# Eight modulation blocks in places of their own, and the convolution's norm inside the first attention

## The chip, the cores and the metric

The kernel runs on one core of a Trainium2 chip. The metric is the device time of one launch in microseconds (us). One core has TensorE (PE, matrix products), VectorE (DVE), ScalarE (ACT), GpSimd (POOL) and SyncE (SP, whose queue issues most transfers).

## The reference

Two transformer layers over 128 context tokens and 256 latent tokens, width 1024, all in 32-bit floats. The part that this case touches is the start of layer 0:

```python
def run_layer(l, x, cond, shared, mix_p, ffn_p, ctx):
    m = jax.nn.silu(cond) @ ada_w + ada_b
    sh1, sc1, g1, sh2, sc2, g2 = jnp.split(m[:, None, :], 6, axis=-1)
    h = rms_norm(x, n1_g) * (1.0 + sc1) + sh1
    o, state = mixer_even(h, mix_p, ctx)
    x = x + g1 * o
...
def conformer_conv(u, dw_w, dw_b, ln_g, ln_b):
    a, b = jnp.split(u, 2, axis=-1)
    g = a * jax.nn.sigmoid(b)
    y = depthwise convolution of g, 31 taps, 512 channels
    y = layer_norm(y + dw_b, ln_g, ln_b)
    return jax.nn.silu(y)
...
def mixer_even(h, p, ctx):
    z = h @ w_in
    u, q, k, v = jnp.split(z, EVEN_SPLITS, axis=-1)
    conv = conformer_conv(u, dw_w, dw_b, ln_g, ln_b)
    a = attend(q, k_all, v_all)          # 8 heads, after per-head norm and rotary
    return jnp.concatenate([conv, a], axis=-1) @ w_out, state
```

## The kernel before

The 384 tokens are three tiles of 128 (NT = 3). Every weight matrix product is split: the 32-bit operand x is a rounded part (Wh, hTh) and a rest (Wl, hTl), and PE does three products of such parts for one. Weights come in units of up to 1 MB. A unit lands in one of three places of `raw` (RING = 3), ACT casts it to Wh and DVE subtracts to get Wl (`split_to`, lines 1039 and 2057); each of Wh and Wl has three places too.

The modulation m of a layer comes from 24 blocks of 256 columns of ada_w, 1 MB each, which take turns with the units in the same ring; the list `order` fixes the sequence. For a block PE multiplies the condition vectors by the landed rows (`aside_product`, 16 small products, line 1583), ACT copies the rows out (`aside_out`), and PE spreads them over the partitions (`front_spread`, line 1758, and `aside_spread`). The first eight blocks (FRONT = 8) hold the shift and scale of the first norm, and nothing of the input projection can start without them: features 2p and 2p + 1 of the normed, turned input hT need blocks 2p and 2p + 1. PE turns the features (line 1527), ACT applies scale and shift (`front_features`, line 1100), DVE makes hTh and hTl. The first convolution unit's products are made feature by feature (`conv_products`, k = 0 to 7, lines 1773 to 1775); in the kernel before, k = 0 to 3 stand in PE's program ahead of block 7's product. The input projection has seven units: two of the convolution, three of q, k and v, two of the convolution.

SP issues block and unit loads in the sequence of `order`, each after a wait for the last user of its place. POOL issues the transfers of the gains, of the caches and of the gate biases. Four channel groups of the convolution have 31 taps each: three groups by an ACT multiplication (`tap`, line 1138) and a POOL addition (line 935), the fourth by DVE alone.

The first attention, `attend(0)`, has 24 steps s (three tiles by eight heads). Scores of two steps are made together; DVE takes the row minimum, ACT the exponential, PE turns the probabilities one step later, DVE copies them (PT), and PE multiplies by the values two steps later, where it also does a block of the modulation, to step 21. ACT and DVE make taps of the convolution between their parts of the steps. Behind the attention the last tile of its result is turned (`o_transpose`), split by ACT and DVE, and the convolution gets its layer norm: `average(0)` (PE, line 1696) makes the mean of the four groups, DVE subtracts it and squares, `average(1)` makes the variance, ACT takes the root, DVE the reciprocal, and ACT applies Silu. The output projection has four units: ou and ou + 1 take the attention's half of the inputs (`out_part(0, 0)` and `out_part(1, 0)`), ou + 2 and ou + 3 the convolution's.

The order on each engine is the program's, written out by hand; semaphores count up and an engine waits for a value.

## Time and profile before

| | |
|---|---|
| time, median of 3 runs | 1410.58 us (1409.72 to 1410.68) |
| time of the profiled execution | 1410.37 us |
| its span, first to last instruction | 1408.5 us |
| mean granted clock of TensorE | 0.932 |
| PE busy | 1280.5 us, 91% of the span |
| DVE, ACT, POOL busy | 896.6, 758.0, 293.4 us |
| moved by transfers | 277.67 MB, 197 GB/s on the mean |

The profile is one execution. The profiled time is 1.9 us longer than the span, and lies 0.2 us from the median. Lines are those of the kernel before. A row of the timeline gives the start, the time from start to end, engine, line, what is written from what, and in brackets the idle time before it with what ended that. "x16" counts instructions that were merged into a row.

### The profile page before, as it was taken

What the parts mean: (1) busy time and instruction counts of PE and PEld (TensorE: products, weight loads), DVE (VectorE), ACT (ScalarE), POOL (GpSimd) and SP (SyncE); (2) the same over time, 40 slices, a digit from 0 to 9 for tenths busy, and PEclk for the clock granted to TensorE, in tenths of its full rate; (3) what the DMA queues carried; (4) which work ended last, traced back from release to release, by engine and by line L of the source; (5) the groups of instructions that cost most, each with busy time, mean ns of one, the idle gap of its engine ahead of it and who ended that gap; (6) DMA issues with size and microseconds to landing.
All of it is one profiled execution on the core that took longest, in us unless ns stands there. A gap on an engine that the chain in (4) does not pass through costs nothing.

```text
span 1408.5 us, 19755 instructions
## 1 busy us (share of the span) xinstructions
PE 1280.5 (91%) x7731; PEld 1125.5 (80%) x7731; DVE 896.6 (64%) x1149; ACT 758.0 (54%) x1098; POOL 293.4 (21%) x248
## 2 busy tenths in 40 slices
PE   5896899899999998987968898999999999999895
PEld 3794567799899987984656697889989989889793
DVE  1448756453433345665575524889789789799776
ACT  3467664542323225323355324677777877777673
POOL 0368850100110012000023021011312303213113
PEclk9997899999999998995986796999999999999998
DMA  9842993153443354421921121699899899899882
GB/s 311 238 134 88 303 331 122 59 165 98 143 147 106 98 170 136 125 70 62 333 64 61 31 83 47 224 332 336 263 347 322 277 337 327 277 340 319 285 294 79
DMA packets 178361, 277.67 MB, mean 197 GB/s; under 512 B 7121, under 2 KB 105193, under 8 KB 178265
## 3 DMA queue, kind: packets, MB, share of 16 engines
q1 hardware_dynamic: 176040, 269.87, 57.8%
q0 software_dynamic: 2224, 6.49, 1.7%
q8 instruction: 64, 1.05, 0.3%
q14 instruction: 33, 0.26, 0.1%
HBM read 274.02 MB, written 2.31 MB: 196 GB/s over the span
## 4 chain that ended last, share of the span: by engine, by line
PE 75%; DVE 10%; issue 8%; ACT 4%; DMA 2%; POOL 1%; SPq 1%; DVEq 0%; ACTq 0%; POOLq 0%
PE psB L1994 5%; PE psB L1996 5%; PE psB L1995 5%; PE psB L1497 4%; PE psB L1499 4%; PE psB L1498 4%; PE psA L1994 4%; PE psA L1996 4%; PE psA L1995 4%; PE psB L1583 3%; PE psB L1638 2%; PE psB L1733 2%; PE psB L1732 2%; PE psB L1734 2%; PE psA L1618 2%
## 5 line engine op out<-in xcount | busy, mean ns | idle before, releaser
L2619 DVE TENSOR_TENSOR Wl<-raw,Wh 128x1408 fp32r<-128x1408 f32 (+2 forms) x144 | 247.1, 1739 | 57.5 <-ACT Wh L1397 56.7
L2057 DVE TENSOR_TENSOR Wl<-raw,Wh 128x2048 fp32r<-128x2048 f32 (+4 forms) x64 | 133.9, 2097 | 141.6 <-ACT Wh L1039 141.2
L1397 ACT CAST Wh<-raw 128x1408 fp32r<-128x1408 f32 (+2 forms) x144 | 197.0, 1375 | 27.5 <-PE psA L1996 14.5
L1039 ACT CAST Wh<-raw 128x2048 fp32r<-128x2048 f32 (+4 forms) x64 | 109.9, 1724 | 116.4 <-PE psB L1734 64.2
L1994 PE MATMUL psA<-Wh,hTh 128*128 128x352 f32 x360 | 118.3, 329 | 0.7 <-ACT hTl L1403 0.7
L1996 PE MATMUL psA<-Wh,hTl 128*128 128x352 f32 x360 | 116.7, 324 | 0.0
L1995 PE MATMUL psA<-Wl,hTh 128*128 128x352 f32 x360 | 116.1, 323 | 0.0
L935 POOL TENSOR_TENSOR yc<-yc,work 128x414 f32<-128x414 f32 x90 | 101.1, 1145 | 52.8 <-ACT work L1138 50.2
L1497 PE MATMUL psB<-Wh,hTh 128*128 128x256 f32 (+2 forms) x356 | 104.2, 293 | 7.8 <-DVE Wl L2057 2.0
L1498 PE MATMUL psB<-Wl,hTh 128*128 128x256 f32 (+2 forms) x356 | 103.6, 291 | 0.0
L1499 PE MATMUL psB<-Wh,hTl 128*128 128x256 f32 (+2 forms) x356 | 103.6, 291 | 0.0
L1006 POOL TENSOR_TENSOR scr<-scr,work 128x512 f32<-128x512 f32 x9 | 11.7, 1299 | 386.3 <-ACT work L1458 386.3
L1994 PE MATMUL psB<-Wh,mTh 128*128 128x512 f32 x198 | 79.0, 399 | 0.0
L1996 PE MATMUL psB<-Wh,mTl 128*128 128x512 f32 x198 | 78.3, 395 | 0.0
L1995 PE MATMUL psB<-Wl,mTh 128*128 128x512 f32 x198 | 78.3, 395 | 0.0
L1497 PEld LDWEIGHTS psB<-Wh,hTh 128*128 128x128 f32 x356 | 69.6, 196 | 9.6 <-issue 3.2
L949 POOL TENSOR_TENSOR x<-x,work 128x512 f32<-128x512 f32 x12 | 15.2, 1297 | 272.8 <-DVE work L2327 272.8
L1499 PEld LDWEIGHTS psB<-Wh,hTl 128*128 128x128 f32 x356 | 69.7, 196 | 0.3
L1498 PEld LDWEIGHTS psB<-Wl,hTh 128*128 128x128 f32 x356 | 69.7, 196 | 0.3
L1996 PE MATMUL psB<-Wh,hTl 128*128 128x352 f32 x216 | 69.7, 323 | 0.0
L1994 PE MATMUL psB<-Wh,hTh 128*128 128x352 f32 x216 | 69.7, 323 | 0.0
L1995 PE MATMUL psB<-Wl,hTh 128*128 128x352 f32 x216 | 69.5, 322 | 0.0
(376 smaller groups left out, 3398.7 us busy)
## 6 DMA issues: line engine op xcount, KB each, us to landing
raw<-in_l_moe_w SPq DMA_DIRECT2D x108, 704.0 KB, 5.7
raw<-in_l_ada_w SPq DMA_DIRECT2D x48, 1024.0 KB, 6.0
raw<-in_l_ffn_w SPq DMA_DIRECT2D x28, 1024.0 KB, 5.3
raw<-in_l_moe_w SPq DMA_DIRECT2D x27, 768.0 KB, 6.4
gate_b<-in_l_moe_w SPq DMA_DIRECT2D x18, 768.0 KB, 7.0
gate_b<-in_l_moe_w SPq DMA_DIRECT2D x18, 704.0 KB, 5.8
raw_tail<-in_l_moe_w SPq DMA_DIRECT2D x18, 704.0 KB, 5.6
raw<-in_l_w_in SPq DMA_DIRECT2D x11, 1024.0 KB, 5.6
```

The lines of the kernel that those rows point to most:

```text
L935: pool.tensor_tensor(yc[:, c, :], yc[:, c, :], tap_product(n), ALU.add).then_inc(conv_chain_p, 1)
L1039: act.copy(hi_of(u), raw_of(u)).then_inc(hi_ready, 1)
L1397: act.copy(half_of(Wh, h), raw_half(h)).then_inc(half_hi, 1)
L1497: pe.matmul(o, sh, mh, start=(k == 0), stop=False)
L1498: pe.matmul(o, sh, ml, start=False, stop=False)
L1499: last = pe.matmul(o, sl, mh, start=False, stop=(k == n - 1))
L1583: last = pe.matmul(aside_bank(d)[CG * q:CG * (q + 1), 0:YN], cpad32[:, k, :], aside_raw(d)[:, k, :], start=(k < NCG), stop=(k >= KD - NCG))
L1994: pe.matmul(o, stat[0][:, k, :], vh, start=(k == 0), stop=False)
L1995: pe.matmul(o, stat[0][:, k, :], vl, start=False, stop=False)
L1996: last = pe.matmul(o, stat[1][:, k, :], vh, start=False, stop=end)
L2057: dve.tensor_tensor(lo_of(u), raw_of(u), hi_of(u).bitcast(F32), ALU.subtract).then_inc(lo_ready, 1)
L2619: dve.tensor_tensor(half_of(Wl, h), raw_half(h), half_of(Wh, h).bitcast(F32), ALU.subtract).then_inc(half_lo, 1)
```

## The change

The first eight modulation blocks get memory of their own, `front_raw` with four places, so the ring of three holds units only until block 8. SP's sequence at the start is written out: blocks 0 to 2, constants, x, blocks 3 to 5, unit 0, blocks 6 and 7, units 1 to 4; block d waits for the use of block d - 4. The gains, four cache reads and the gate biases of layer 0 are issued by SP behind unit 4 and no more by POOL. In PE's program block 7's product stands ahead of all of the first unit's products, and its spread between k = 1 and k = 2.

ACT makes three taps in every step of the first attention until none is left. The convolution's average is made at step i = 21 of PE's loop (LN_AT), the mean is subtracted and the squares are made by DVE at its steps 21 and 22, and the second average stands right behind the loop. The root is taken by ACT ahead of its split of the last tile. The last tile's turning stands behind the second average, and the output's first two tiles wait for the splits of tiles 0 and 1 only. Unit ou + 2 is split later than before, behind the convolution's Silu.

```diff
+FRONT_PLACES = 4
...
+LN_AT = 21
...
+            ("arow", [P, FRONT, YN], F32), ("front_raw", [P, FRONT_PLACES, SLOT], F32))
...
-        order = ([("block", d) for d in range(FRONT - 2)] + [("unit", 0)] +
-                 [("block", d) for d in range(FRONT - 2, FRONT)] + [("unit", u) for u in range(1, base["out", 0])] +
+        order = ([("unit", u) for u in range(base["out", 0])] +
                  [("block", d) for d in range(FRONT, FRONT + EARLY)] +
...
+            if a == 0:
+                turned += LN_AT <= s
...
+        def lngroup(n):
+
+            return first["attend0"]["T"] + (8 * NT + NT if n else LN_AT + NT - 1)
...
+            if d < FRONT:
+                return front_raw[:, d % FRONT_PLACES, :].rearrange("p (k n) -> p k n", k=KD)
...
+        def block_landed(d):
+
+            if d < FRONT:
+                return front_landed[d % FRONT_PLACES], 16 * (d // FRONT_PLACES + 1)
+            return aside_landed[(d - FRONT) % RING], 16 * ((d - FRONT) // RING + 1)
...
-            load_in_order(0, RING)
+            for d in range(3):
+                load_block(d)
...
-            load_in_order(RING, len(order))
+            load_block(3)
+            for d in range(FRONT_PLACES, FRONT):
+                sp.wait_ge(aside_used, d - FRONT_PLACES + 1)
+                load_block(d)
+                if d == 5:
+                    load_in_order(0, 1)
+            load_in_order(1, SMALL_LOADS)
+
+            sp.wait_ge(psT_full, 2)
+            sp.wait_ge(spread_full, FRONT)
+            for name, view in G.items():
+                sp.dma_start(view, A[name].partition_broadcast(P)).then_inc(gains_in, 16)
+            sp.dma_start(cckv[:, :], A["cache_l1_mla_ckv"][0]).then_inc(cache_in, 16)
+            sp.dma_start(ckr[:, :], A["cache_l1_mla_krope"][0]).then_inc(cache_in, 16)
+            sp.dma_start(ck0[:, :], A["cache_l0_gqa_k"].rearrange("b s h d -> (b s) (h d)")).then_inc(cache_in, 16)
+            sp.dma_start(cv0[:, :], A["cache_l0_gqa_v"].rearrange("b s h d -> (b s) (h d)")).then_inc(cache_in, 16)
+            for gate in range(2):
+                for c in range(2):
+                    src = A["l0_ada_b"][(3 * gate + 2) * D:(3 * gate + 3) * D]
+                    sp.dma_start(gate_b[:, gate, c, :], src.partition_broadcast(P)).then_inc(gate_bias_in[0], 16)
+            load_in_order(SMALL_LOADS, len(order))
...
-            pool.wait_ge(aside_landed[(FRONT - 1) % RING], 16 * ((FRONT - 1) // RING + 1))
-            for name, view in G.items():
-                pool.dma_start(view, A[name].partition_broadcast(P)).then_inc(gains_in, 16)
-            pool.dma_start(cckv[:, :], A["cache_l1_mla_ckv"][0]).then_inc(cache_in, 16)
-            pool.dma_start(ckr[:, :], A["cache_l1_mla_krope"][0]).then_inc(cache_in, 16)
...
-            gate_bias(0)
             pool.wait_ge(psT_full, 2)
             pool.wait_ge(spread_full, FRONT)
-            pool.dma_start(ck0[:, :], A["cache_l0_gqa_k"].rearrange("b s h d -> (b s) (h d)")).then_inc(cache_in, 16)
-            pool.dma_start(cv0[:, :], A["cache_l0_gqa_v"].rearrange("b s h d -> (b s) (h d)")).then_inc(cache_in, 16)
             pool.memset(cpad[:, :, :], 0.0).then_inc(pool_chain, 1)
...
-                        for _ in range(3 if s < 9 else 2):
+                        for _ in range(3):
                             tap()
...
+                if a == 0:
+                    table_of(ACT.Sqrt)
+                    square_root(hf[:, 1, :], hf[:, 0, :], 1.0, eps_ln)
                 if a != 1:
                     o_split(a, NT - 1)
...
-            split_to(ou + 2)
-            table_of(ACT.Sqrt)
-            square_root(hf[:, 1, :], hf[:, 0, :], 1.0, eps_ln)
+            split_to(ou + 1)
...
+                    if a == 0 and i == LN_AT:
+                        average(0)
-                if a != 1:
+                if a == 2:
                     o_transpose(a, NT - 1)
...
-                g = first["lnorm"]["T"] + n
-                pe.wait_ge(ln_in, n + 1)
+                g = lngroup(n)
+                if n == 0:
+                    pe.wait_ge(conv_chain, CW)
+                    pe.wait_ge(conv_chain_p, adds_before(len(p_taps)))
+                else:
+                    pe.wait_ge(ln_in, 1)
                 free_t(g)
...
             for d in range(FRONT):
-                if d == FRONT - 1:
-                    for k in range(4):
-                        pe.wait_ge(hT_lo, H["norm0"] + k + 1)
-                        conv_products(k)
                 aside_product(d)
...
-            front_spread(FRONT - 1)
-            for k in range(4, KD):
+            for k in range(KD):
+                if k == 2:
+                    front_spread(FRONT - 1)
                 pe.wait_ge(hT_lo, H["norm0"] + k + 1)
                 conv_products(k)
...
-            average(0)
+            average(1)
+            o_transpose(0, NT - 1)
             pe.wait_ge(spread_free, LATE_0)
+            pe.wait_ge(hT_lo, H["att0"] + NT - 1)
+            out_part(0, 0, (0, 1))
             pe.wait_ge(hT_lo, H["att0"] + NT)
-            out_part(0, 0, (0, 1))
-            average(1)
             out_part(0, 0, (2,))
             out_part(1, 0)
             pe.wait_ge(hT_lo, H["conv"] + CT)
...
+            def centred():
+
+                g = lngroup(0)
+                dve.wait_ge(psT_full, g + 1)
+                for c in range(CT):
+                    ins = dve.tensor_tensor(yc[:, c, :], yc[:, c, :], psT[g % 2][:, 0:COUT], ALU.subtract)
+                    if c < CT - 1:
+                        link(ins)
+                ins.then_inc(psT_free, 1)
+                dve.wait_ge(psT_free, g + 1)
+
+            def squared():
+
+                for c in range(CT):
+                    ins = dve.tensor_tensor(cpad[:, c, 0:COUT], yc[:, c, :], yc[:, c, :], ALU.mult)
+                    if c < CT - 1:
+                        link(ins)
+                ins.then_inc(ln_in, 1)
+
+            def variance_out():
+
+                g = lngroup(1)
+                dve.wait_ge(psT_full, g + 1)
+                link(dve.tensor_copy(hf[:, 0, 0:P], psT[g % 2][:, 0:P]))
+                dve.tensor_copy(hf[:, 0, P:TOK], psT[g % 2][:, 2 * PAD + P:COUT]).then_inc(psT_free, 1)
+                dve.wait_ge(psT_free, g + 1)
+
             taps = [0]
...
+                    if a == 0 and i == LN_AT:
+                        centred()
+                    if a == 0 and i == LN_AT + 1:
+                        squared()
+                if a == 0:
+                    variance_out()
+                    nothing().then_inc(ms_ready, 1)
+                    asked[0] += 1
                 if a != 1:
                     o_low(a, NT - 1)
 
...
-            while taps[0] < CW:
-                tap()
-
-            dve.wait_ge(conv_chain, CW)
-            dve.wait_ge(conv_chain_p, adds_before(len(p_taps)))
-            nothing().then_inc(ln_in, 1)
-            split_to(ou + 2)
-            g = first["lnorm"]["T"]
...
-            ask_root(nothing())
+            split_to(ou + 1)
+            dve.wait_ge(root, asked[0])
             link(dve.reciprocal(hf[:, 0, :], hf[:, 1, :]))
```

## Rows read from the trace of the kernel before

**Rows 1.** The page: busy time and share of the span of each engine.
```profile
PE 1280.5 (91%) x7731; PEld 1125.5 (80%) x7731; DVE 896.6 (64%) x1149; ACT 758.0 (54%) x1098; POOL 293.4 (21%) x248
```
**Rows 2.** Windows: length, busy time of PE, PEld, DVE, ACT, POOL; clock, DMA share, GB/s.
```profile
0.00:40.27 40.27, 24.08 (x157) 13.58 (x158) 10.25 (x28) 16.28 (x40) 2.38 (x8) 1.00 0.93 290
67.19:94.60 27.41, 27.41 (x216) 27.41 (x217) 13.39 (x16) 17.23 (x23) 17.36 (x15) 0.94 0.65 191
142.00:150.00 8.00, 5.95 (x70) 3.69 (x69) 7.93 (x12) 5.34 (x14) 8.00 (x8) 1.00 1.03 331
150.00:158.00 8.00, 6.37 (x38) 3.74 (x40) 3.04 (x7) 4.89 (x14) 6.83 (x7) 0.54 0.71 236
159.97:191.60 31.63, 31.63 (x311) 21.28 (x309) 24.15 (x45) 21.14 (x57) 21.71 (x22) 0.99 0.99 321
191.60:208.40 16.80, 16.80 (x180) 12.60 (x176) 5.94 (x13) 13.17 (x34) 11.05 (x12) 1.00 1.05 348
208.40:219.20 10.80, 5.80 (x14) 3.10 (x13) 7.94 (x10) 5.80 (x7) 0.00 (x0) 0.68 0.59 197
219.20:255.20 36.00, 35.87 (x154) 28.47 (x152) 23.31 (x34) 17.79 (x28) 6.38 (x5) 1.00 0.44 139
```
**Rows 3.** Timeline of PE in the front, 36 to 68 us.
```profile
37.71 1.52 PE L1527 MATMUL psT<-cst,work 128*128 128x128 f32 x6
40.27 0.66 PE L1773 MATMUL psA<-hTh,Wh 128*128 128x384 f32 x1 [1.04 <-DVE Wl L2057]
...
46.69 1.07 PE L1583 MATMUL psB<-raw,cpad 128*32 128x256 f32 x16
...
56.52 0.45 PE L1497 MATMUL psA<-hTh,Wh 128*128 128x384 f32 x1 [0.71 <-DVE Wl L2057]
...
67.19 0.39 PE L1497 MATMUL psB<-Wh,hTh 128*128 128x256 f32 x1 [2.04 <-DVE Wl L2057]
```
**Rows 4.** Timeline of POOL, ACT and DVE in the front.
```profile
38.09 0.71 POOL L898 DMA_DIRECT2D gains<-in_l_q_norm_g  x1 [37.65 <-DMA raw<-in_l_ada_w]
...
40.63 1.72 ACT L1100 ACTIVATE hf<-psT,mod,scale 128x128 f32<-128x128 f32 x4 [2.48 <-DVE scale L2098]
...
50.24 1.72 ACT L1100 ACTIVATE hf<-psT,mod,scale 128x128 f32<-128x128 f32 x4 [0.63 <-DVE scale L2098]
...
54.18 2.28 DVE L2057 TENSOR_TENSOR Wl<-raw,Wh 128x2048 fp32r<-128x2048 f32 x1
...
62.83 1.91 ACT L1039 CAST Wh<-raw 128x2048 fp32r<-128x2048 f32 x1 [7.56 <-DMA raw<-in_l_w_in]
```
**Rows 5.** Transfers up to 90 us, with the median time to landing; an issue on POOL.
```profile
raw<-in_l_w_in SPq DMA_DIRECT2D x3, 1024.0 KB, 18.0
...
46.27 2.12 POOL L907 DMA_DIRECT2D gate_b<-in_l_ada_b  x4
```
**Rows 6.** Timeline of POOL and PE in the attention's three-tap steps.
```profile
129.14 21.64 POOL L935 TENSOR_TENSOR yc<-yc,work 128x414 f32<-128x414 f32 x18 [1.60 <-ACT work L1138]
...
152.78 1.93 PE L1583 MATMUL psB<-raw,cpad 128*32 128x256 f32 x16
...
157.70 1.93 PE L1583 MATMUL psB<-raw,cpad 128*32 128x256 f32 x16
```
**Rows 7.** Timeline of PE behind the attention.
```profile
211.81 0.96 PE L1658 MATMUL psT<-cst,work 128*128 128x128 f32 x4 [3.39 <-DVE marks L2176]
...
214.38 5.25 PE L1696 MATMUL psT<-yc,cst 128*128 128x414 f32 x8 [1.61 <-DVE marks L2176]
...
224.94 2.94 PE L1696 MATMUL psT<-cpad,cst 128*128 128x414 f32 x8
```
**Rows 8.** Timeline of DVE and ACT in the convolution's norm.
```profile
219.67 2.45 DVE L2419 TENSOR_TENSOR yc<-yc,psT 128x414 f32<-128x414 f32 x4
...
229.47 2.55 DVE L2435 RECIPROCAL hf<-hf 128x384 f32<-128x384 f32 x1 [0.68 <-ACT hf L1058]
...
237.48 3.72 ACT L1039 CAST Wh<-raw 128x2048 fp32r<-128x2048 f32 x2
```

More of the change, by code:

```diff
@@ L46 @@
 RING = 3
+SMALL_LOADS = 5
 S = 3
@@ L187, in trunk_step @@
         raw_tail = sb("raw_tail", [P, 2048])
[L189 to L190 removed]
+        stage_c, stage, stage_w, arow, front_raw = phase(
+            ("stage_c", [2 * KD, P], F32), ("stage", [P, P], F32), ("stage_w", [P, P], F32),
+            ("arow", [P, FRONT, YN], F32), ("front_raw", [P, FRONT_PLACES, SLOT], F32))
         zq, cpad, yc, qT0, kT0, PT0, ck0, cv0 = phase(
@@ L348, in trunk_step @@
                 takes("prep0", t=4)
-                takes("attend0", a=24, b=3, t=24 + NT)
-                takes("lnorm", t=2)
+                takes("attend0", a=24, b=3, t=24 + NT + 2)
             else:
@@ L375, in trunk_step @@
         mods_ready = sem("mods_ready")
-        gate_bias_in = sem("gate_bias_in")
+        gate_bias_in = [sem(f"gate_bias_in{l}") for l in range(2)]
         c_in, c_turned = sem("c_in"), sem("c_turned")
         aside_landed = [sem(f"aside_landed{i}") for i in range(RING)]
+        front_landed = [sem(f"front_landed{i}") for i in range(FRONT_PLACES)]
         aside_used = sem("aside_used")
@@ L537, in otgroup @@
             f = first[f"attend{a}"]["T"] + (NT if a == 2 else 0)
-            return f + otile_at(t) + t if t < NT - 1 else f + 8 * NT + NT - 1
+            return f + otile_at(t) + t if t < NT - 1 else f + 8 * NT + NT - 1 + 2 * (a == 0)
+        def lngroup(n):
+            return first["attend0"]["T"] + (8 * NT + NT if n else LN_AT + NT - 1)
         def ckvT(h):
@@ L2205, in gate_out @@
                 dve.wait_ge(spread_full, d + 1)
-                dve.wait_ge(gate_bias_in, 16 * 4 * (blocks[d][0] + 1))
+                dve.wait_ge(gate_bias_in[blocks[d][0]], 16 * 4)
                 dst, src = spread_view(d)
```

38 lines of the change are left out of this document (10 added, 28 removed).

## The prediction

> **What bounds the kernel now.** I read the page first: TensorE (PE) is busy for 91% of the span [rows 1]. So a gain must take idle or slow PE time away, and the table by stage says where that is [rows 2]. The change touches only what lies before 255.2 us. Later work waits for this stretch in series, and its weight transfers wait for places that the work frees, so I carry the shift to the end at full size. In the first 67.19 us PE runs in pieces. From 67.19 to 94.60 it is full; from 94.60 to 159.97 the convolution's taps and VectorE's (DVE's) norms hold it back; from 159.97 to 208.4 it is full again. Between 208.4 and 219.2 it does 5.80 us of work in 10.80 us, at a mean granted clock of 0.68. After that it is full to 255.2 [rows 2].
>
> Why the front is slow is read next, in PE's rows [rows 3]. Block 7's product starts at 46.69, behind four of the eight steps k of the first convolution unit, which start at 40.27. But block 7 had landed by 38.09, since POOL's first instruction waited for nothing else [rows 4]. Everything of features 6 and 7 follows that product: ScalarE (ACT) makes them at 50.24, DVE splits unit 1 at 54.18, and PE starts unit 1 at 56.52 [rows 3, 4]. Unit 1's products end near 65.2, and unit 2 starts only at 67.19, because its weights landed just before ACT's cast at 62.83 [rows 3, 4]: that load had waited for a place in the ring of three. Behind this stall the stretch to 94.60 has a mean granted clock of 0.94 [rows 2], so part of it ran at the lower of the two levels, 1.2 GHz.
>
> **Front: the change in steps.** (1) Blocks 0 to 7 get four places of their own, units 0 to 2 have the ring to themselves. The DMA engines are already 93% full up to 40.27 [rows 2] and the same bytes come first, so block 7 lands at most 2 us earlier. The gain is elsewhere: units 1 and 2 no longer wait for a place. They now land behind block 7, 3.6 us each at the 290 GB/s of that stretch (1.05 MB), by about 45 instead of 62.8 [rows 2, 4].
> (2) Block 7's product moves ahead of all convolution products. PE reaches it when the turning of features 4 and 5 ends, near 38.8 (37.71 less some 0.4 for block 6, plus 1.52) [rows 3]. It takes 1.93, its small spread about 0.9, and features 6 and 7 are turned as their two banks come free behind ACT's pieces of 40.63 to 42.35, so PE is done near 43.1 [rows 3, 4]. So unit 0 starts 2.8 us later than now; k = 0 and 1 (12 products at 0.17 to 0.32) end at 45.2 to 46.9, the spread of block 7 at 45.7 to 47.9. A copy and the modulation (0.7) come before ACT makes features 6 and 7, and from that start to unit 1's first product it is 6.3 us today (50.24 to 56.52) [rows 3, 4]. Unit 1 therefore starts at 52.7 to 54.9; I take 53.4, nearer the quick end since PE no longer stands still ahead of it: a gain of 3.1 (1.6 to 3.8). PE's other six steps fill that time.
> (3) Unit 2 then follows unit 1 directly: the wait of 2.04 before 67.19 goes [rows 3]. And 67.19 to 94.60, 27.41 at a mean clock of 0.94, is 25.8 at 1.00: 1.6 more if no stall pulls the clock down, 0 if something else does. Front: 3.1 + 2.0 + 1.6 = **6.7 earlier**, bounds 3.6 and 7.4.
> (4) POOL's transfers (the gains, four cache reads, four gate biases: 21 issues of about 0.54 each) go to SP's queue, behind unit 4's load, which waits for unit 1's split near 53 [rows 5]. Queued behind them are units 5, 6 and the blocks. 21 x 0.54 = 11.3 us, so unit 5 is issued by 65 and, at the longest median landing of a w_in load, 18.0 [rows 5], is there by 83. It is wanted when the three middle units end, near 87, less 1.9 and 2.3 for its casts. I cost that at 0, bound 1. POOL's own clearing of cpad loses two issues ahead of it; nothing.
> One rule of the Trainium skill speaks against (4): "DMA: Bandwidth & Descriptors", section "Issuing engines are not separate DMA queues", says that moving a transfer to another engine only saves the time of issuing it. By it the sum has nothing for the transfers themselves, which is what I put.
>
> **Attention: what is put in.** (5) ACT makes three taps a step to step 18, where it made three to step 8 and then two. Each tap needs one POOL add. In the three-tap steps POOL ran without a gap, 18 adds in 21.64, 1.20 each [rows 6]. The ten steps from 159.97 to 191.60 take 31.6; POOL has 20 adds and two transfer issues there and is busy 21.71, so an add is 1.03 [rows 2]. They will have 30 adds. At 1.03 that is 30.9, less than PE needs anyway, so no cost; at 1.20 it is 36.0. I take 1.13 (six steps still have DVE's taps beside them, four don't), 33.9: **2.3 later**, bounds 0 and 4.4. ACT is busy 21.14 in the ten steps; ten more taps fit.
> The Trainium skill's "GPSIMD Engine Reference", section "Specifications", has POOL and DVE share their SBUF interfaces, with contention when a DVE instruction reads two SBUF inputs. DVE's own taps are such instructions and last to step 15; by that rule the first six steps would run at 1.20 an add and four at 1.03, 34.0 in all. The rows (1.20 beside DVE's taps, 1.03 with fewer of them) agree.
> (6) The first average moves in behind step 21. At full clock its eight passes take 2.94, as the second one's do, against 5.25 where it is now, behind PE's idle time [rows 7]; the wait for the last add is covered by the two steps in between. DVE's two groups of four (2.45 and as much for the squares [rows 8]) come into the next two steps. DVE does 5.94 us in the 16.80 from 191.60 to 208.4 [rows 2], 1.1 a step of 3.1. So in two steps it will have 2.2 + 4.9 = 7.1 in 6.2: 0.9 stands, the rest is hidden by PE's own steps. If that cover failed, all 4.9 would stand. The last value product thus ends at 208.4 + 2.9 + 0.9 = 212.2 in today's times.
> (7) Behind it the second average (2.94) covers DVE's split of the output's first unit ou and the scaling of the last rows, for which PE now waits 3.39; then the turning (0.96), and the first two tiles of the output start at once, without the 1.61 for DVE's last split [rows 7]. The output starts at 212.2 + 2.9 + 1.0 = 216.1. Now it starts at 219.2, and 2.9 more go to the average in its middle: 222.1. **6.0 earlier**, bounds 2.0 (the cover of step 6 fails) and 6.9.
> (8) ACT and DVE are less far ahead there. The reciprocal starts 1.6 behind the second average today (227.9 to 229.47); it will have ACT's copy of the last tile and the cast and split of unit ou + 1 in between (0.6 + 1.9 + 2.3), so 215.1 + 1.6 + 4.8 = 221.5. From there to ACT's next cast it is 8.0 (229.47 to 237.48) [rows 8], and ou + 2 takes 1.9 + 2.3: ready at 233.7. PE wants it after six tiles. Twelve take 36.0 less 2.9 now [rows 2], 2.76 each, so at 216.1 + 16.6 = 232.7. **1.0 later**, bounds 0 and 2.5.
>
> **Sum.** 6.7 - 2.3 + 6.0 - 1.0 = 9.4 against the profiled execution, whose own time is 1410.37 (span 1408.5 and 1.9 around it) beside the median 1410.58. 1410.4 - 9.4 = **1401**. Bounds: 7.4 - 0 + 6.9 - 0 = 14.3 earlier, and 3.6 - 4.4 + 2.0 - 2.5 - 1.0 = -2.3, later. Not all ends come together; the forecast's own range is 1396.5 to 1406.
>
> **Rivals.** *A, the front gives nothing.* The ring, not the order of the products, might hold block 7, or the features' chain slip behind a later unit 0. For it: unit 0 does start later, by 2.8. Against: block 7 lay ready for 8.6 us [rows 3, 4]. Then 0 - 2.3 + 5.0 = 2.7 earlier: 1408.
> *B, the taps cost more.* POOL's adds pace ten more steps and PE's shares of idle rise; if the clock row drops once or twice, as in 150 to 158 (0.54 after a stretch with PE busy 5.95 of 8.00), each such step costs 4.92 (152.78 to 157.70) instead of 3.2 [rows 2, 6]. Four such steps: 6.9 more, 2.5 earlier in all: 1408 as well.
> *C, slower than before.* The same mechanism in every one of the ten steps: PE at the lower of its two levels from step 9 on. Ten steps at 4.92 are 49.2 against 31.6, 17.6 later, and the average is 5.25 again (2.3). 6.7 - 17.6 - 2.3 + 5.0 = -8.2: 1418.6. It decides from where every step leaves PE idle for a quarter, as in 142 to 150, ahead of the low stretch. Against: at a pace of 3.4 a step PE's own work (31.6 in ten, without gaps) fills 93%.
> *D, the change does not do what it says:* the last add comes late, so that the average waits inside the attention with DVE and PE behind it. Each us of that is a us lost; 3 adds (3.4) at most can be outstanding. 6 earlier in all: 1404.4, within the forecast's range.
>
> **Chances.** Forecast with D 0.74 (D 0.08), A 0.09, B 0.10, C 0.05, better than 1396.5 0.02. This kernel's measurement can tell about 0.2% (2.8 us) from no change, so faster means below 1407.8. A and B straddle that bound: I give 0.11 of their 0.19 to faster. Faster 0.87, same 0.08, slower 0.05. For 8 in 10 the range takes in the bounds at the good end and most of A and B: 1396 to 1408.
>
> **What would show each step.** Unit 1's first product at 52.7 to 54.9 and unit 2 about 8.6 later without a wait; a granted clock of 1.00 from there; the gains' issues on SP after 53; POOL's adds of steps 9 to 18 nearly without gaps; two groups of averages, one behind step 21 near 2.9 us long, one right ahead of the last turning; no wait of 3.39 on DVE; a short wait at the third part of the output. The forecast falls if unit 1 still starts after 56, if the ten steps take over 36 us, or if PE stands idle behind the averages.

## The result and the profile after

The changed kernel takes 1406.22 us (median of 16 runs, 1403.83 to 1409.31) beside 1409.65 for the kernel before (16 runs, 1406.97 to 1414.07). The ratio is 0.9973 with a 95% interval of 0.9964 to 0.9982: it is faster by 0.27%, some 3.8 us (the medians alone differ by 3.4). The forecast was 1401, 9.4 us faster. The sign is right. The time lies 0.2 us outside the forecast's own range (1396.5 to 1406) and inside the one given for 8 in 10 (1396 to 1408), which takes in the rivals A and B; less than half of the gain came. The profiled execution took 1404.72 us, with a span of 1402.8.

The page of the kernel after, busy time of PE, and the rows of work of PE and of its clock in 40 slices:

```profile
PE 1272.0 (91%) x7731; PEld 1118.1 (80%) x7731; DVE 898.8 (64%) x1148; ACT 757.9 (54%) x1098; POOL 282.0 (20%) x227
...
PE   5986899899999998987968898999999999999895
PEclk9898999899999999997977695999999999999998
```

PE's share is what it was [rows 1]: both kernels are bound by PE with holes at the sides, and the page can't show a third of a per cent. The table by stage can. Its columns are those of [rows 2]. The stretches of the kernel after are: up to unit 0; unit 1; units 2 and 3; what follows; two that stand beside those of the attention in [rows 2]; the end of the attention; the output; the norm behind it.

```profile
0.00:42.90 42.90, 26.25 (x183) 15.10 (x184) 12.30 (x33) 18.34 (x45) 0.20 (x4) 0.92 1.04 317
53.81:62.10 8.29, 8.29 (x48) 8.29 (x49) 5.12 (x4) 3.60 (x4) 0.00 (x0) 1.00 0.49 150
62.10:79.68 17.58, 17.58 (x146) 17.38 (x145) 4.20 (x6) 6.25 (x8) 4.02 (x4) 1.00 1.00 260
79.68:91.70 12.02, 8.16 (x56) 8.19 (x56) 6.25 (x7) 7.98 (x11) 9.89 (x7) 0.86 0.64 200
150.00:158.00 8.00, 7.40 (x52) 4.05 (x52) 3.07 (x7) 5.46 (x17) 6.62 (x7) 0.67 0.78 252
158.09:193.39 35.30, 32.55 (x314) 21.59 (x314) 28.88 (x47) 27.15 (x69) 31.41 (x32) 1.00 0.91 298
193.39:216.79 23.40, 22.48 (x189) 14.93 (x188) 13.53 (x26) 9.56 (x26) 2.16 (x3) 1.00 0.85 278
216.79:252.00 35.21, 33.21 (x147) 26.85 (x145) 23.42 (x30) 22.19 (x32) 6.42 (x5) 1.00 0.54 178
255.97:266.30 10.33, 9.82 (x38) 8.89 (x39) 3.80 (x10) 3.54 (x8) 0.00 (x0) 0.59 0.00 0
```

Three things are to be read. PE runs from 53.81 to 79.68 without a hole, where it stood for 2.04 us before. Then, where the kernel before had full work [rows 2], it does 8.16 us of work in 12.02. And the ten steps of the attention last 35.3 us from ACT's tenth activation to its twentieth. Between the same two activations it was 32.0 before (159.97 to 191.97; the window of 31.63 in [rows 2] ends 0.4 sooner).

PE's timeline in the front, which answers to [rows 3]:

```profile
38.98 1.94 PE L1614 MATMUL psB<-front_raw,cpad 128*32 128x256 f32 x16
...
42.90 0.67 PE L1810 MATMUL psA<-hTh,Wh 128*128 128x384 f32 x1
...
46.52 0.50 PE L1795 MATMUL psA<-cst,arow 128*128 128x2 f32 x4
...
53.81 0.44 PE L1528 MATMUL psA<-hTh,Wh 128*128 128x384 f32 x1 [0.40 <-DVE Wl L2092]
...
79.41 0.28 PE L1530 MATMUL psB<-Wh,hTl 128*128 128x256 f32 x1
83.54 0.50 PE L1528 MATMUL psB<-Wh,hTh 128*128 128x256 f32 x1 [3.86 <-DVE zq L2461]
83.83 0.42 PE L1529 MATMUL psB<-Wl,hTh 128*128 128x256 f32 x1
```

Block 7 is multiplied at 38.98, unit 0 starts at 42.90 and unit 1 at 53.81, all where the forecast put them. The hole is the row at 83.54: PE waits 3.86 us for a copy on DVE, and the products behind it take 0.42 where the same ones took 0.28 before the wait. Who is late is read on the other engines, the queue of SP first, then ACT and DVE, all of the kernel after:

```profile
53.78 0.37 SPq L823 DMA_DIRECT2D raw<-in_l_w_in  x1
54.27 0.51 SPq L887 DMA_DIRECT2D gains<-in_l_q_norm_g  x1
...
62.59 4.31 SPq L895 DMA_DIRECT2D gate_b<-in_l_ada_b  x4
66.95 9.93 SPq L823 DMA_DIRECT2D raw<-in_l_w_in  x4
76.92 1.70 SPq L828 DMA_DIRECT2D raw<-in_l_ada_w  x1
```

```profile
62.51 1.91 ACT L1069 CAST Wh<-raw 128x2048 fp32r<-128x2048 f32 x1 [3.72 <-PE psB L1530]
...
78.83 1.90 ACT L1069 CAST Wh<-raw 128x2048 fp32r<-128x2048 f32 x1 [10.47 <-DMA raw<-in_l_w_in]
...
86.63 1.89 ACT L1069 CAST Wh<-raw 128x2048 fp32r<-128x2048 f32 x1
```

```profile
71.09 0.42 DVE L2461 COPY zq<-psB 128x256 f32<-128x256 f32 x1 [2.46 <-PE psB L1530]
80.77 2.29 DVE L2092 TENSOR_TENSOR Wl<-raw,Wh 128x2048 fp32r<-128x2048 f32 x1 [9.26 <-ACT Wh L1069]
82.98 1.08 DVE L2461 COPY zq<-psB 128x256 f32<-128x256 f32 x3
```

SP issues unit 4 at 53.78, then 21 small transfers until 66.9, and only then unit 5. Unit 5 lands at 78.8. ACT had come to its cast at 68.36 (78.83 less 10.47). It could not have begun it there, though: the cast writes one of the three places of Wh, and PE must be done with the unit in it. The same cast in e2_units_first, an experiment below in which unit 5 is there in time:

```profile
70.47 1.90 ACT L1069 CAST Wh<-raw 128x2048 fp32r<-128x2048 f32 x1 [2.79 <-PE psB L1530]
```

With 2.79 taken off, the unit is 7.7 us late and not 10.47. DVE's split of unit 5 waits for ACT's cast, and behind that split in DVE's program stand the copies of the unit before. They empty the psB banks that PE wants next: three of them come in a bunch at 82.98. So unit 5 stopped PE although PE had not reached unit 5.

The attention's ten steps and what follows, POOL and then PE, which answer to [rows 6] and [rows 7]:

```profile
160.71 15.59 POOL L965 TENSOR_TENSOR yc<-yc,work 128x414 f32<-128x414 f32 x13
...
175.22 17.28 POOL L965 TENSOR_TENSOR yc<-yc,work 128x414 f32<-128x414 f32 x15
```

```profile
165.05 0.66 PE L1669 MATMUL psB<-zq,PT 128*128 128x64 f32 x4 [1.38 <-DVE PT L2300]
...
172.46 0.52 PE L1657 MATMUL psT<-cst,work 128*128 128x128 f32 x3 [1.21 <-DVE PT L2300]
...
201.35 3.05 PE L1733 MATMUL psT<-yc,cst 128*128 128x414 f32 x8
...
213.14 3.00 PE L1733 MATMUL psT<-cpad,cst 128*128 128x414 f32 x8
216.38 0.66 PE L1691 MATMUL psT<-cst,work 128*128 128x128 f32 x4 [0.24 <-DVE marks L2211]
...
234.72 0.47 PE L1709 MATMUL psA<-Wh,hTh 128*128 128x512 f32 x1 [1.33 <-DVE Wl L2092]
```

POOL starts an add every 1.20 us at first and every 1.15 later. It is not busy all of that time (31.41 of 35.30 in the table): the adds themselves take 1.08 us on the median while DVE's own taps run, and 0.92 behind the last of these, which ends at 181.7. What each of the two waits for in the ten steps, and the adds on both sides of 181.4 (least, median and most in ns):

```profile
ACT work L1168 <- POOL yc L965: 5.0, 11, 0.6
POOL yc L965 <- ACT work L1168: 1.4, 1, 1.4
L965 POOL TENSOR_TENSOR yc<-yc,work x6: 1062/1080/1202, 175.2 to 181.4; 128x414 f32<-128x414 f32 x6
L965 POOL TENSOR_TENSOR yc<-yc,work x13: 915/919/1079, 181.4 to 194.9; 128x414 f32<-128x414 f32 x13
```

ACT waits for POOL eleven times, POOL for ACT once. The first average takes 3.05 where it took 5.25 [rows 7]. The waits of 3.39 and 1.61 behind the attention are gone; 0.24 is left of them.

### The profile page after: what moved, and what is told of

Same layout as the page of the kernel before. It is cut to its first block, busy times and chain, and to the rows that moved or that the text cites. A ratio compares the mean times of both kernels' runs of the same rounds, so it can differ in the third digit from the quotient of the medians.

```text
span 1402.8 us, 19755 instructions
## 1 busy us (share of the span) xinstructions
PE 1272.0 (91%) x7731; PEld 1118.1 (80%) x7731; DVE 898.8 (64%) x1148; ACT 757.9 (54%) x1098; POOL 282.0 (20%) x227
## 4 chain that ended last, share of the span: by engine, by line
PE 69%; DVE 12%; issue 9%; ACT 4%; POOL 3%; DMA 2%; SPq 1%; DVEq 0%; POOLq 0%; ACTq 0%
PE psB L2029 5%; PE psB L2031 5%; PE psB L2030 5%; PE psB L1528 4%; PE psB L1530 4%; PE psB L1529 4%; PE psA L2029 3%; PE psA L2031 3%; PE psA L2030 3%; POOL yc L965 3%; DVE Wl L2665 2%; PE psB L1770 2%; PE psB L1769 2%; PE psB L1771 2%; PE psA L1528 2%
```

## The experiments

Besides the times, one comparison is made inside each profiled execution. ACT's activation of each attention step gives a time for it: exp(0) for the first step, exp(9) and exp(19) for the tenth and the twentieth. With PE's first product of the norm behind the output, these are the times, as differences from the kernel before (128.09, and 259.72 for the norm):

```
kernel                      exp(0)  exp(9) to exp(19), us long   norm   whole, from the ratio
before                        -        32.0                       -       -
after                        -1.4      35.3                      -3.8    -3.8 (-5.1 to -2.5)
e1_pool_issues               -7.7      34.9                     -10.0    -9.6
e2_units_first               -7.6      37.0                      -8.3    -7.5
e3_split_later               -8.1      35.0                     -10.4    -9.9
e5_attention_only            -0.3      36.2                      -1.3    -3.7
e6_front_only                -8.4      32.2                      -8.0    -7.1
e7_taps_only                 +1.9      34.8                      +5.0    +0.1
e8_later_and_early_taps      -5.9      35.0                      -8.9    -7.5
e9_unit_4_behind             -1.2      36.2                      -2.1    -1.8
e10_unit_5_ahead             -5.6      34.9                      -7.8    -7.5
e11_pool_and_later           -7.8      36.2                      -8.8    -9.3
```

**The late unit.** The theory: a unit that lands late stops ACT and DVE in their program order, and the copies behind it stop PE. Its rivals: contention of the transfers, or a front whose gain is absorbed later anyway. Three kernels take the lateness away in three ways. The first gives the 21 issues back to POOL, and nothing else:

```diff
-            sp.wait_ge(psT_full, 2)
-            sp.wait_ge(spread_full, FRONT)
-            for name, view in G.items():
-                sp.dma_start(view, A[name].partition_broadcast(P)).then_inc(gains_in, 16)
...
+            pool.wait_ge(*block_landed(FRONT - 1))
+            for name, view in G.items():
+                pool.dma_start(view, A[name].partition_broadcast(P)).then_inc(gains_in, 16)
```

> Changed kernel, but the 21 small transfers (gains, caches, gate biases of layer 0) are issued by POOL again, as before the change. Theory (queue): in the changed kernel unit 5's load stood behind 21 issues on SP (54.3 to 66.9 us), ACT waited 10.5 us for its landing, and in program order ACT's taps and DVE's copies of the unit before stood behind its cast and split, so PE lost 3.9 us at 83.5 and some at the lower clock: without it the attention starts 4 to 5.5 us earlier (near 120.5 instead of 125.3), time about 1401.5. Rival (contention): the 2.9 MB of these transfers cost the unit loads their time whatever queue issues them: time within 1 us of the changed kernel, 1406, and a wait of ACT for w_in of 5 us or more stays. Rival (absorbed): what the front gains is lost at DVE's norms: the wait goes, the attention starts less than 1.5 us earlier.

It takes 1399.41 us, ratio to before 0.9932 (0.9908 to 0.9956): 9.6 us faster than before, and 5.8 more than the change itself. The attention starts 6.3 us earlier than in the changed kernel, more than the 4 to 5.5 expected. One sign of the rival did show: ACT waits 6.11 us for a w_in load. It is unit 4's, whose cast starts at 63.70 where the changed kernel has it at 62.51, and PE does not wait.

The second leaves the issues on SP and puts units 5 and 6 ahead of them:

```diff
-SMALL_LOADS = 5
+SMALL_LOADS = 7
```

> Changed kernel, but SP loads units 5 and 6 ahead of the 21 small transfers (one constant, SMALL_LOADS, 7 instead of 5). Theory (queue): as the run with POOL's issues, attention 4 to 5.5 us earlier, time about 1401.5; the gains land by 85, ahead of their use near 88. Rival (contention): unit 5 still late, 1406. Rival (gains late): DVE waits for the gains after the middle units instead, 2 to 4 us, time 1404.

1401.33 us, ratio 0.9947 (0.9928 to 0.9967). The wait before unit 5 is gone here too; its ten steps are 2.1 us longer than those of e1_pool_issues, to which I come below.

The third leaves the queue as the change has it, so that unit 5 is still late, and takes only the program order away. Unit 5 is cast and split in the pass that handles unit 6, behind the copies:

```diff
                 u = base["in", 0] + AHEAD_CONV + j
-                step(u)
+                if j != 1:
+                    step(u)
```

(and the same on ACT).

> Changed kernel, queue left as it is, but ACT and DVE take the cast and split of unit 5 one middle unit later (together with unit 6's). Theory (program order): unit 5's weights are not wanted by PE until near 88, only ACT's and DVE's order makes PE wait at 83.5; so the wait of 3.9 goes though the weights land at 78.8 as before, time 1401 to 1403. Rival (data): PE wanted the weights themselves, or the two late splits make it wait at unit 5's products instead: time 1405 to 1407.

1398.98 us, ratio 0.9930 (0.9903 to 0.9958), 2 us below the 1401 to 1403 expected. Its ACT rows and then its DVE rows show the same late transfer with nothing behind it:

```profile
76.81 1.91 ACT L1069 CAST Wh<-raw 128x2048 fp32r<-128x2048 f32 x1 [4.32 <-DMA raw<-in_l_w_in]
...
80.17 1.91 ACT L1069 CAST Wh<-raw 128x2048 fp32r<-128x2048 f32 x1 [1.45 <-DMA raw<-in_l_w_in]
```

```profile
75.23 0.42 DVE L2463 COPY zq<-psB 128x256 f32<-128x256 f32 x1 [2.46 <-PE psB L1531]
78.11 0.42 DVE L2463 COPY zq<-psB 128x256 f32<-128x256 f32 x1 [2.46 <-PE psB L1531]
78.75 2.29 DVE L2093 TENSOR_TENSOR Wl<-raw,Wh 128x2048 fp32r<-128x2048 f32 x1 [0.22 <-ACT Wh L1069]
```

The unit lands no sooner than about 76.8, the copies go out on time, and PE has no wait. So contention among the transfers is not what PE waited for: they are those of the changed kernel. It was the order of the work on ACT and DVE together with the late landing. How much of the lateness is the issue and how much the transfers themselves, this kernel does not tell; But in e1_pool_issues the same bytes move and unit 5 is there in time (its cast waits 0.39 us, for PE), so its place in SP's queue is enough to make it late.

Then the cause was varied in size. One unit more behind the small transfers:

```diff
-SMALL_LOADS = 5
+SMALL_LOADS = 4
```

> The changed kernel with SMALL_LOADS = 4 for 5: unit 4 too stands behind the 21 small transfers in SyncE's queue. If a unit that lands late is what the change lost, through the cast that stands ahead of the copies in the programs, then the loss grows by a unit: unit 4 is issued near 67 instead of 53.8 and lands near 79, TensorE runs out of work near 70 instead of 79.7 and starts again near 83.5, which is 8 to 10 us more than the 3.86 it waits in the changed kernel. The kernel is then at 1413 to 1416, slower than the kernel before. If the time was lost in some other way (contention, the granted clock), one unit more behind the small transfers changes little: within 2 us of the changed kernel's 1406.

1407.11 us, ratio 0.9987 (0.9975 to 0.9999). The expected 1413 to 1416 is missed, and the number is inside what the rival allowed. The rows of its SP, ACT and PE say why:

```profile
45.80 0.35 SPq L887 DMA_DIRECT2D gains<-in_l_q_norm_g  x1
...
58.62 3.42 SPq L823 DMA_DIRECT2D raw<-in_l_w_in  x2
```

```profile
69.12 1.90 ACT L1069 CAST Wh<-raw 128x2048 fp32r<-128x2048 f32 x1 [11.65 <-DMA raw<-in_l_w_in]
```

```profile
73.83 0.55 PE L1528 MATMUL psB<-Wh,hTh 128*128 128x256 f32 x1 [4.11 <-DVE zq L2461]
```

The small transfers no longer stand behind unit 4, which waits for a place until 53.78, so they start at 45.80, 8.5 us sooner. Unit 4 is issued at 58.62, not near 67 as I had it, and unit 5 follows it at once. So the lateness did not grow, it moved to unit 4: ACT waits 11.65, PE 4.11. Of ACT's wait 3.72 is there in the changed kernel too, for PE (the row at 62.51), so unit 4 is 7.9 late. Unit 5 in the changed kernel is 7.7 late, and PE waits 3.86. In both, 3.8 us of lateness are covered by the work PE still has. From the start of the cast to PE's next product it is 4.71 in both (69.12 to 73.83, 78.83 to 83.54). The experiment thus did not double the cause, and its total tells nothing against the rival; the row of PE, the same wait a unit earlier, speaks for the theory.

One unit fewer behind them:

```diff
-SMALL_LOADS = 5
+SMALL_LOADS = 6
```

> The changed kernel with SMALL_LOADS = 6 for 5: unit 5 alone goes ahead of the small transfers, unit 6 stays behind them. In the changed kernel unit 5 came 10.5 us after ScalarE first wanted it and TensorE lost 3.9, so about 6.6 us of lateness are covered. Unit 6 is wanted near 79 and lands near 83 by the same distance from its issue: 4 late, covered. So the kernel should be as e2_units_first, 1401.3 within 1. If any unit behind the small transfers costs its lateness in full, it is at 1404 to 1405.

1401.48 us, ratio 0.9947 (0.9932 to 0.9962), e2_units_first again as expected. The expectation took 6.6 us as covered, from the full 10.47; it is 3.8. Here unit 6 is late, and still less than that:

```profile
82.28 1.90 ACT L1069 CAST Wh<-raw 128x2048 fp32r<-128x2048 f32 x1 [3.82 <-DMA raw<-in_l_w_in]
```

ACT waits 3.82, of which it would wait 0.72 for PE with the unit there (e2_units_first), so unit 6 is 3.1 late, and PE does not wait. In the profiled execution ACT's table load behind the units is 1.9 us later than with unit 6 ahead too (90.85 for 88.92), and the attention starts 2.1 later. The lateness may thus reach the attention past PE, through ACT's own work; the medians don't show it.

Both cures together, the issues on POOL as in e1_pool_issues and this:

```diff
+                if j != 1:
+                    step(base["in", 0] + AHEAD_CONV + j)
```

> Both cures of the late unit in one: the small transfers issued by GpSimd (as e1_pool_issues) and unit 5's split with unit 6's (as e3_split_later). Both cure the same wait, so the sum is no better than one of them: 1399 within 1. If the program order costs something of its own even where unit 5 is on time, 1 to 2 us less, 1397 to 1398, the fastest of all.

1400.04 us, ratio 0.9934 (0.9920 to 0.9948): no more than either alone, as for two cures of one wait.

**The halves by themselves.** The front alone is the kernel before with the first part of the change and units 5 and 6 issued ahead of the small transfers, attention and norm untouched:

```diff
-        order = ([("block", d) for d in range(FRONT - 2)] + [("unit", 0)] +
-                 [("block", d) for d in range(FRONT - 2, FRONT)] + [("unit", u) for u in range(1, base["out", 0])] +
+        order = ([("unit", u) for u in range(base["out", 0])] +
...
+SMALL_LOADS = 7
```

> The kernel before with the first part of the change alone, and with units 5 and 6 issued ahead of the 21 small transfers, so that the late landing of unit 5 is out of it: four places of their own for the blocks, all eight before the convolution; attention and its norm as before. By the steps the front's gain (3.1 + 2.0 + 1.6) stays whole: exp(0) 6.7 to 7.7 us earlier than before, and the kernel 6 to 7.5 us faster than before, about 1403. If the gain of the front only moved a wait into the attention (taps of GpSimd start late and their end sets the end of it), the kernel is within 3 us of the one before.

1402.82 us, ratio 0.9950 (0.9934 to 0.9965), 7.1 us faster. exp(0) is 8.4 earlier, and the norm is still 8.0 earlier: what the front gives is carried through the attention nearly whole.

The second part alone:

```diff
-                        for _ in range(3 if s < 9 else 2):
+                        for _ in range(3):
...
+                    if a == 0 and i == LN_AT:
+                        average(0)
```

> The kernel before with the second part of the change alone: three taps in every step, average, centring, squares and root inside the first attention; the front, its order of transfers and their queues stay as before. By the steps as the two traces now give them: the ten steps from exp(9) to exp(19) take 35.3 instead of 32.0 us (3.3 later), the stretch from the block after exp(19) to the output is 6.3 shorter, the split of one output unit fewer in it costs 1.3 at out_part: 1.7 us faster than before, between 1 and 3.5. The theory that the front's program order took the missing 6 us needs this part to give about what it gives in the changed kernel. The rival, that this part hardly gives anything or costs, and that the 3.4 us of the changed kernel are the front's, expects 0 or slower here.

1406.13 us, ratio 0.9974 (0.9963 to 0.9986), 3.7 us faster, just above the expected 3.5, with an interval of 2.0 to 5.2. Its trace gives less: 1.0 between exp(0) and the norm. That is the second of two levels in the table. Between exp(0) and the norm the second part gives 2.2 to 2.4 in the changed kernel, e1, e3 and e10, but 1.0 to 0.7 in e5, e9, e11 and e2. The ten steps show where: they last 34.9 to 35.3 us in the first four and 36.2 to 37.0 in the others. The clock of one window, the same 8 us in e3_split_later, e5_attention_only and e2_units_first, tells them apart; it is the column behind the last bracket:

```profile
158.00:166.00 8.00, 6.40 (x66) 4.41 (x66) 7.01 (x9) 6.10 (x18) 7.14 (x7) 1.00 1.03 331
```

```profile
158.00:166.00 8.00, 8.00 (x54) 4.59 (x46) 5.61 (x11) 4.66 (x14) 6.53 (x7) 0.53 0.74 239
```

```profile
158.00:166.00 8.00, 7.21 (x39) 4.84 (x40) 4.74 (x8) 4.48 (x13) 6.24 (x6) 0.57 0.68 218
```

At 0.53 nearly all of the window ran at 1.2 GHz. In e5, e9, e11 and e2 the low stretch, which lay at 150 to 158 before [rows 2], reaches into the ten steps (in e11, whose ten steps start at 152.2, it is the window from 150 to 158, at 0.52). These ten steps are 1.3 to 2.1 us longer than the others. That the clock makes the difference is what the windows suggest; what decides where the low stretch falls was not tried.

**The taps.** Their price was measured twice. In the first of two kernels, the changed one with the last ten of the 93 taps of ACT and POOL left out, part of the convolution is missing, and the steps from 9 on make two taps each again:

```diff
+        p_taps = p_taps[:-10]
...
-                        for _ in range(3):
+                        for _ in range(3 if s < 9 else 2):
```

> Changed kernel, but the last ten of the 93 taps of ACT and POOL are left out (two a step from step 9 on; the output of one channel group is not the reference's), the norm inside the attention unchanged. Theory (POOL paces): POOL's adds ran without a gap from step 0 to 18 and set the pace of the ten steps (35.3 us against 32.0 before); with 20 adds in them they take 32 again, time 3.3 us less than the changed kernel, about 1403. Rival (transfers or PE pace those steps, the other 3 us come from waits of DVE's copies): less than 1 us is gained.

The total is 1474.32 us (ratio 1.0469, 1.0442 to 1.0495) and no measure: with other values the router sends tokens to other experts, and the later work is another. That I had not thought of when I expected a total. The steps come ahead of the router and can be read:

```profile
159.70:191.72 32.02, 32.02 (x314) 21.67 (x313) 24.17 (x45) 21.42 (x58) 22.23 (x22) 0.99 0.99 320
```

With 20 adds in the ten steps (POOL busy 22.23) they last 32.0 us as before; with 30 they last 35.3. ACT's multiplications went with the adds, so the length alone does not say which of the two sets the pace. The waits do: with 20 taps POOL waits 8.2 us for ACT in the ten steps, with 30 only 1.4, and ACT waits 5.0 for POOL. With 30 the adds set the pace.

The second kernel is the one before with three taps in every step:

```diff
-                        for _ in range(3 if s < 9 else 2):
+                        for _ in range(3):
```

> The kernel before with three taps in every step of the attention instead of two from step 9 on, and nothing else. The ten steps then last 35.3 instead of 32.0 us as in the changed kernel. What it gives back: the norm after the attention finds its taps done. In before, ten taps (about 13 us of GpSimd and ScalarE) lay behind step 19 and beside the last steps; if they were hidden there, the kernel is 2.5 to 3.3 us slower than before, about 1412.5; if the convolution's end set the start of the norm in before, part comes back and it is within 1.5 us of before.

1410.37 us beside 1410.32, ratio 1.0001 (0.9991 to 1.0012): no difference, where I expected 2.5 to 3.3 us. The other expectation, within 1.5 us because the norm would start sooner, has the right number, but its reason is not in the trace. Inside the profiled execution the expected cost is there: 34.8 us for the ten steps, 2.8 more, and from exp(0) to the norm 3.0 more. It starts its attention 1.9 later than before with the same front, which is how much two executions of equal code differ there. By the end of the span 3.0 of the 5.0 are back, in a stretch that this edit does not touch. So the price of the ten taps is shown for the attention, and not for the whole kernel. I return to this below.

**Taps moved out of the attention.** If POOL paces the steps, fewer taps in them should be a gain. This is e3_split_later with one tap more in each of ACT's passes ahead of the attention:

```diff
-                for _ in range(6):
+                for _ in range(7):
...
-                for _ in range(4):
+                for _ in range(5):
```

> The changed kernel with the order of the split as in e3_split_later (unit 5 is cast and split together with unit 6, behind the copies), and with seven taps instead of six in each of the qkv units and five instead of four in each norm behind them, so that fewer taps are left for the attention. If GpSimd's taps are what paces steps 9 to 19 (35.3 us, 3.3 above before), the attention ends 3 to 5 us sooner than in e3_split_later while exp(0) is at most 1.5 later: 1395 to 1397.5. If ScalarE's products for the taps delay the splits of the qkv units or VectorE's norms by as much as they save, it is equal to e3_split_later, about 1399, or above it.

1402.51 us, ratio 0.9947 (0.9927 to 0.9968), no better than e3_split_later: the second of the two expectations. From exp(0) to exp(19) it takes 65.7 us, where e3_split_later takes 66.8: 1.1 gained. exp(0) itself comes 2.2 later, and two executions of equal code differed by 1.9 there. As far as the two traces go, the taps cost ahead of the attention more than they save in it; the runs of this kernel lie far apart (1398.8 to 1409.0).

The lowest medians are those of e3_split_later and e1_pool_issues, 1399.0 and 1399.4 us, both clear of the changed kernel; e11, e2 and e10 are not told apart from them by their intervals.

## Why the prediction was right in sign and wrong in size

**Steps 1 and 2, the front's new order: right.** Unit 1 at 53.81, forecast 53.4 (52.7 to 54.9). The gain was 2.7 of the 3.1. In the profiled execution the clock was 0.92 up to 42.90 and 0.94 up to 40.27, while that of e3_split_later, with the same code there, was 1.00 up to 40.27; in it the same stage is 1.6 us ahead of the changed kernel (ACT's table load at 53.77 in the trace of before is 3.95 earlier there, 2.32 in the changed kernel).

**Step 3, no wait before unit 2: right, and taken back.** PE has no hole from 53.81 to 79.68. At that point the front's 2.7 + 2.0 were in hand. The 1.6 for the clock did not come: behind the new wait the clock is 0.86 again. Where the new wait is missing, e1, e2, e3, e6 and e11 start the attention 7.6 to 8.4 us earlier, against the forecast 6.7 (e10, with unit 6 late, 5.6).

**Step 4, 21 transfers in SP's queue at a cost of 0 to 1: this is the step that failed.** The issue time was right: 21 in about 12.7 us, 11.3 forecast, unit 5 issued at 66.95 (65 forecast) and landed at 78.8 (by 83 forecast). Wrong was the deadline. I took the time at which PE comes to unit 5's products, 87, less the cast and the split. But ACT casts and DVE splits unit 5 while PE works on the units before, and in both programs this stands ahead of work that PE wants sooner. The trace of before had the row, ACT's cast of unit 5:

```profile
77.66 1.90 ACT L1039 CAST Wh<-raw 128x2048 fp32r<-128x2048 f32 x1 [3.10 <-PE psB L1499]
```

ACT was free for it 3.10 earlier, at 74.56, and waited for PE to leave a place of Wh. With the front 6.7 earlier the cast would start at 71.0; 71.2 is what the changed kernel gives (68.36 and 2.79). To this come the 3.8 us that PE's work covers, which only the runs show, e9_unit_4_behind the same as the changed kernel. So the unit was due at 74.8, not 83. A landing at 78.8 is 4.0 too late, and PE's wait is 3.86. None of the signs that the prediction named was about this deadline; only the clock of 1.00 behind unit 2 failed to come. The whole step from e3_split_later to the changed kernel, 6.4 us at the table load behind the units (96.11 in the trace of before; 7.36 earlier against 0.92), is 3.9 for the wait, 1.6 for the profiled execution's slower front, and 0.9 that remain of PE's loss at the lower clock behind the wait. PE itself loses 1.7 there: from unit 1's first product to the convolution unit behind the middle ones it takes 39.94 us (53.81 to 93.75), in e3_split_later 34.36 (52.19 to 86.55), and 3.86 of the 5.58 between them is the wait. The ratios give 6.1 for the step (9.9 less 3.8), with intervals of 5.9 to 13.7 and 2.5 to 5.1 for the two.

At this step I had weighed a rule of the Trainium skill ("DMA: Bandwidth & Descriptors", section "Issuing engines are not separate DMA queues"): moving a transfer to another engine saves no more than the time of issuing it. The runs agree: e1_pool_issues has the same transfers issued by POOL and is 5.8 us faster than the changed kernel, and the 12.7 us of issuing ahead of unit 5 are what it takes off SP. I had read the rule as a reason to put the transfers at 0, and had not asked whose time of issuing was scarce.

**Step 5, the taps: right mechanism, too small.** 3.3 us for 2.3 (bounds 0 and 4.4); 2.8 in e7_taps_only. POOL starts its adds in the ten steps every 1.20 and then every 1.15 us, not every 1.13, the figure that I took, and not every 1.03 once DVE's taps are over. The two figures behind the 1.13 are of two kinds: 1.20 is the time from one add to the next where POOL is never idle, 1.03 the busy time of an add in steps where it waits for ACT in between. DVE's own taps end at 181.7, in step 15 as forecast. The Trainium skill's "GPSIMD Engine Reference", section "Specifications", has POOL and DVE contend for a shared interface when DVE reads two SBUF inputs. An estimate by it was 34.0 us for the ten steps, with a quicker pace in the last four; measured are 35.3. The trace agrees with the rule for the adds themselves, 1.08 us beside DVE's taps and 0.92 behind them, and not with what I made of it for the pace, 1.20 then 1.15: POOL stands for a little between two adds, and what holds it there is not shown.
In four of the ten experiments a stretch at the lower clock goes with 1.3 to 2.1 us more. That is rival B in a mild form: one stretch of it and not four steps.

**Steps 6 and 7, average and root inside the attention: right.** From the start of block 19's product to the start of the output it is 16.4 us (200.35 to 216.79), where it was 19.8 (199.31 to 219.15): 3.4 earlier. From there to the start of the output's last product it is 34.2 us (to 250.94), where it was 35.5 (to 254.69) with the average inside; without the 1.33 of step 8 that is 2.7 less. Together 6.1, and 6.0 was forecast. The average took 3.05 for 2.94, and DVE's two groups of four (2.45 at 204.44, 2.46 at 208.32) cost PE one wait of 0.50.

**Step 8, one unit fewer split ahead: right.** 1.33 us of wait before the third part of the output, 1.0 forecast.

**The sum.** Steps 5 to 8 were forecast at 2.7 and gave 2.4 between exp(0) and the norm: -3.3, 6.1 and -1.3, another 0.5 between exp(0) and exp(9), which no step had, and 0.4 that I can't place. The front was forecast at 6.7 and gave 1.4 at exp(0). Together 3.8 at the norm, and the ratio says 3.8. Of the rivals, A has about the right number for the whole (1408) and the wrong reason: the front did give its gain, as e6_front_only shows, and lost it 25 us later. C did not come: PE stands idle for 1.4 and 1.2 us in the ten steps, not for a quarter of each. D did not come: the average starts behind its block without a wait. The miss is thus in the main one: a deadline taken from the wrong engine. Two smaller ones, the clock's 1.6 in step 3 and the 1.0 in step 5, are beside it.

## What to carry to other kernels

A transfer is due when the first instruction that waits for it could start without it, not when its data are used. Read that time from the row of the cast or copy that takes it in: it starts when it is at the head of its engine's program and its other waits are over (here for a free place). Subtract what the rest of the change gains, add what the engine at the end still has to do (3.8 us here), and look at what stands behind that instruction. Small transfers put into a weight queue cost their whole issue time, here 12.7 us for 21 of them, and the first large load behind them must bear it. Where a load may be late, put the instruction that waits for it behind the copies that free banks: one condition in two programs did so here and was worth 6 us.

## What the runs showed that I had not expected

The gains of the two halves may not add up. 7.1 and 3.7 us would be 10.8; with both and no wait of PE the kernels give 7.5 (e2_units_first) to 9.9 (e3_split_later). The intervals are too wide to be sure of it: 4.9 to 9.3 and 2.0 to 5.2 for the halves, 5.9 to 13.7 for e3_split_later.

A stage whose code none of these edits touches changes its length with what comes before it. From the table load at 538.4 us to that at 875.6 (times of the kernel before) the trace of before takes 337.2 us. Those of e1, e2, e3, e5, e6, e9 and e11 are 0.0 to 0.7 apart from that. The changed kernel's is 2.9 shorter, e7_taps_only's 3.0, e8_later_and_early_taps's 3.4 and e10_unit_5_ahead's 7.8. The granted clock in it is uneven; of the 20 us from 780 the kernel before and e10_unit_5_ahead show:

```profile
780.00:800.00 20.00, 20.00 (x75) 15.72 (x75) 10.49 (x20) 6.13 (x13) 0.00 (x0) 0.52 0.13 36
```

```profile
780.00:800.00 20.00, 15.96 (x100) 14.38 (x101) 8.75 (x18) 5.08 (x11) 0.74 (x1) 0.83 0.03 2
```

That the difference lies in the clock is what these rows suggest; that it follows from the shift alone wasn't tried. It may be why e7_taps_only has its loss in the trace up to the norm and not in its median; one profiled execution can't show that. A single profiled execution of this kernel thus can't settle a question of 3 us for the whole, while a stretch within it, compared over several kernels, can.
